# Half of the adaLN modulation computed between the attention heads, query projections first, and the tile sums of stick-breaking on GpSimd

## Chip, cores and metric

One Trainium2 chip, all 8 cores, each running the same program on its own queries: 128 prompt tokens with a halo of two, and one sample token. The metric is the device time of the slowest core, in microseconds.

## Reference

```
mod = silu(c) @ w_ada + b_ada                      # 1024 -> 6*1024
sh1, sc1, g1, sh2, sc2, g2 = split(mod, 6)
h = x * (1 + sc1) + sh1
fq, fk, fv, fg, sq, sk, sv, xr, xg = split(h @ w_in)
logf = log_sigmoid(fg + b_fgate); f_cum = cumsum(concat(past_logf, logf))
fox = softmax(fq fk^T * scale + f_cum_q - f_cum_k, causal) @ fv
z = sq sk^T * scale                                # stick breaking, kpos < qpos
log_fail = log_sigmoid(-z); tail = reverse_cumsum(log_fail) - log_fail
sb = exp(log_sigmoid(z) + tail) @ sv
lru = rg_lru(conv(xr)) * gelu(xg)
x = layer_norm(ALPHA * x + g1 * (concat(fox, sb, lru) @ w_out))
h2 = x * (1 + sc2) + sh2
ffn = (gelu(conv(h2 @ w_up_a)) * (h2 @ w_up_b)) @ w_down
y = layer_norm(ALPHA * x + g2 * ffn)
```

Everything is float32; the sample token also attends to 1024 cached rows, gathered by page.

## The kernel before

Weights stream through a ring of four 1 MB slots, and w_ada, in 24 units of 256 columns (1 MB each), through a ring of its own with three slots; SyncE issues both in one order. The eight ada units of sh1 and sc1 come first, interleaved with the projection of xr; the other sixteen are placed in the key projections, which also overlap the recurrent branch on VectorE and ScalarE. After the keys come queries and gate (131 columns wide), then the values in 24 tiles, then twelve heads in a software pipeline, alternately stick-breaking and forgetting, then w_out, the layer norm and the FFN. An ada unit is eight matmuls into four groups of 32 partitions, a copy by ScalarE, two transposes by TensorE, and a reduction and adds by VectorE. The sample token's cached pages use the memory of the ada ring, so their gathers start once the last ada unit is used, and GpSimd's product with the query starts after the query projections. In a stick-breaking head TensorE needs the stick terms and then their sums over the tiles that follow.

Of the kernel before, what the change touches and what calls it, by code (L numbers as in the profile page):

```python
# [12 lines left out]
P = 128  # L13
# [7 lines left out]
SMP = SEQ  # L21
# [55 lines left out]
UNITS = [("k", g) for g in range(3)] + [("q", g) for g in range(3)] + [("g", 0)] + [("v", g) for g in range(3)] + [("out", g) for g in range(4)]  # L77
UNITS += [("up", 0), ("up", 1)]
for _g in range(FT // 2):
# [4 lines left out]
PROJ = [("x", 0), ("x", 1), ("k", 0), ("k", 1), ("r", 0), ("i", 0), ("k", 2), ("k", 3), ("r", 1), ("i", 1), ("k", 4), ("k", 5),  # L84
        *(("q", t) for t in range(6)), ("g", 0), ("g", 1)]
# [4 lines left out]
ADA_IN = {("k", 0): range(8, 12), ("k", 1): range(12, 16), ("k", 3): range(16, 20), ("k", 5): range(20, 24)}  # L90

SAMPLE_PE = {3: (4, 0), 4: (5, 0), 6: (4, 1), 7: (5, 1)}
SAMPLE_DVE = {1: (6, 0), 5: (7, 0), 8: (7, 1)}
SAMPLE_ACT = {3: 0, 6: 1}
# [7 lines left out]
def hybrid_core(nc, i, o):  # L102
    with ExitStack() as ctx:
# [16 lines left out]
        c_in = sb("c_in", [P, KT, 2])  # L120
# [41 lines left out]
        hT = area_h[:].rearrange("p (k n) -> p k n", k=KT)  # L162

# [32 lines left out]
        ident_full, x_weights, ada_mm, ada_out, ada_tr = [sem(n) for n in ("ident_full", "x_weights", "ada_mm", "ada_out", "ada_tr")]  # L196
        smp_out = sem("smp_out")
# [26 lines left out]
        def unit_done(kind, g):  # L224

            return w_used, UNIT_AT[kind, g] + 1
# [33 lines left out]
        DEC = ps[:, 6, 96:384]  # L260

# [3 lines left out]
        def _(sp):  # L265
            def load(n):
                kind, g = UNITS[n]
                if n >= NW:

                    sp.wait_ge(w_used, n - NW + 1)  # L270
                size = KT * (v_cols(g) if kind == "v" else UC)
                sp.dma_start(ring[:, n % NW, 0:size], i["w_" + kind][g]).then_inc(w_full[n % NW], 16)
# [9 lines left out]
            sp.dma_start(ident, i["con"][:, CON["ident"]]).then_inc(ident_full, 16)  # L282
# [20 lines left out]
            for n in range(NW + 2, len(UNITS)):  # L303
                load(n)
# [9 lines left out]
        def _(pool):  # L314
# [18 lines left out]
            pool.wait_ge(ada_mm, len(ADA))  # L333
# [3 lines left out]
            pool.wait_ge(proj_out, PROJ_AT["k", 5] + 1)  # L337
            g.dma_start(o["k"], kT[:, :, SEQ - P:SMP + 1]).then_inc(kept, 16)
# [15 lines left out]
        def _(dve):  # L354
# [13 lines left out]
            step(v.tensor_tensor(c_act[:], c_act[:], c_in[:], ALU.mult))  # L368
# [10 lines left out]
            def take_mod(n):  # L379

                group = ADA[n]
                m = slice(2 * group, 2 * group + 2)
                bias = v_of("b_ada")[:, m].rearrange("p (m c) -> p m c", c=1).to_broadcast([P, 2, 2])
                dve.wait_ge(ada_tr, n + 1)
                parts = ps[:, 7, 0:UC].rearrange("p (m j c) -> p m c j", m=2, j=4)[:, :, 0:2]
# [3 lines left out]
                if group // 4 in (1, 4):  # L389
                    step(v.tensor_scalar(mod[:, m], mod[:, m], 1.0, None, ALU.add))  # L390
                dve.sem_inc(mod_ready, 1)

            dve.wait_ge(vec_full, 16)
            for q in range(4):
# [11 lines left out]
            dve.wait_ge(con_full, 16)  # L406
            v.tensor_copy(ident_b[:], ident)
            step(v.tensor_copy(mask_b[:].rearrange("p t q -> p (t q)"), con[:, CON["foxneg"].start:CON["sbneg"].stop]))


# [45 lines left out]

            conv(0)
            for n in (*ADA_IN["k", 0], *ADA_IN["k", 1]):
                take_mod(n)
            conv(1)  # L460
            recur(0)
            for n in ADA_IN["k", 3]:
                take_mod(n)
            recur(1)
            for n in ADA_IN["k", 5]:
                take_mod(n)
            dve.sem_inc(lru_done, 1)
            dve.wait_ge(proj_out, len(PROJ))
            step(v.tensor_tensor(mix[:, 2 * WT:2 * WT + LT], mix[:, 2 * WT:2 * WT + LT], xg[:], ALU.mult))

            dve.wait_ge(qb_mm, 1)
            v.tensor_copy(q_bc[:], ps[:, 6:8, 0:W]).then_inc(qb_out, 1)
# [119 lines left out]

            def head_scores(s):
                kind, h = HEADS[s]
                if kind == "s":
                    dve.wait_ge(qk_mm, s + 1)
                    for piece, sl in reversed(score_banks(s)):
                        v.tensor_scalar(shaped(stick, sl), piece, BIG, None, ALU.min).then_inc(clipped, 1)
                    return
# [3 lines left out]
            def head_stick(s):  # L603
# [11 lines left out]
            between = {1: [(sample, 0)], 5: [(sample, 1, 0)], 7: [(sample, 1, 1)], 9: [(sample_values, 0), (forget_gates, 0)],  # L615
                       11: [(forget_gates, 1)], 13: [(forget_gates, 2), (sample, 2)], 17: [(sample_values, 1), (sample, 3)],
                       19: [(sample, 4)], 21: [(sample, 5), (head_scores, 0)], 23: [(head_stick, 0)]}
# [42 lines left out]
            for s in range(NH + 2):  # L660
                if s == 1:
                    sample_values(2)
                if s in SAMPLE_DVE:
                    sample(*SAMPLE_DVE[s])
# [38 lines left out]
            dve.wait_ge(kept, 32)  # L703
            scale2, shift2 = mod[:, 4 * KT:5 * KT], mod[:, 3 * KT:4 * KT]
# [59 lines left out]
        def _(act):  # L764
# [10 lines left out]
            a.activation(c_act[:], c_in[:], ACT.Sigmoid).then_inc(c_sig, 1)  # L775
# [50 lines left out]
            def sample_copy(u):  # L826
                act.wait_ge(*unit_done("v", u))
# [40 lines left out]
            between = {10: [forget_logs, sample_logs], 20: [sample_exponentials]}  # L868
            for n in range(0, 3 * TT, 2):
                u, t = n // TT, n % TT  # L870
                if n and t == 0:
                    sample_copy(u - 1)
# [5 lines left out]
                for do in between.get(n, ()):  # L878
                    do()
            head_first(0)  # L880
            sample_copy(2)
# [14 lines left out]
            for s in range(NH + 1):  # L896
                if 1 <= s < NH:
                    head_first(s)
                if s >= 1:
                    head_exp(s - 1)  # L900
                if s in SAMPLE_ACT:

                    kind = SAMPLE_ACT[s]
                    act.wait_ge(d_pv_mm, kind + 1)
                    a.activation(q_bc[:, kind], ps[:, 6, 0:W], ACT.Copy).then_inc(d_pv_out, 1)
# [42 lines left out]
        def _(pe):  # L948
# [18 lines left out]
            def ada_turn(n):  # L967
# [3 lines left out]
                for m in range(2):  # L971
                    last = nc.tensor.transpose(ps[:, 7, m * P:m * P + P], ada_rows[:, n % 2, m * P:m * P + P], ident)  # L972
# [15 lines left out]
            pe.wait_ge(ident_full, 16)  # L988
# [7 lines left out]
            pe.wait_ge(con_full, 16)  # L996

            for n, (kind, t) in enumerate(PROJ):
                b = 3 * (n % 2)
# [44 lines left out]
            def sample(n, kind=0):  # L1044
# [14 lines left out]
                if n == 3:  # L1059
                    pe.wait_ge(d_tot, 1)  # L1060
                    mm(DEC[:, 56:56 + H], ones, d_h[:, 4], start=True, stop=True).then_inc(d_tot_mm, 1)
# [36 lines left out]
            pe.wait_ge(mod_ready, len(ADA))  # L1098
            pe.wait_ge(proj_out, len(PROJ))

            for t in range(2 * WT):
                last = mm(ps[:, 6 + t // WT, t % WT * P:t % WT * P + P], q_smp[:, t:t + 1].to_broadcast([P, P]), ident, start=True, stop=True)
            last.then_inc(qb_mm, 1)
            between = {8: [(sample_sums, 0)], 10: [(sample, 0)], 13: [(gate_sums,)], 16: [(sample_sums, 1), (sample, 1)], 18: [(sample, 2)],
                       21: [(scores, 0)]}
            for n in range(3 * TT):
# [7 lines left out]
                if t == TT - 1:  # L1114

                    pe.wait_ge(*((qb_out, 1), (d_top_ready, 1), (d_zt, 1))[u])
                    for k in range(KT):
                        j = k % 4 * 32
# [263 lines left out]
```

## Time and profile before

| | |
|---|---|
| time, median of 3 | 545.67 us (545.64 to 550.31) |
| profiled execution | 547.9 us, span of its slowest core 546.1 us |
| spans of the 8 cores | 546.1, 545.9, 544.6, 537.3, 543.8, 535.1, 535.4, 541.9 us |
| PE busy | 492.4 us, 90% of the span |
| DVE, ACT, POOL busy | 193.6, 130.5, 22.6 us |
| read from HBM | 87.10 MB |

PE is TensorE, PEld its weight loads, DVE VectorE, ACT ScalarE, POOL GpSimd, SP SyncE. Busy shares are of the span of the slowest core. Which idle time of TensorE counts is read from what ended it; a lower granted clock makes the same matmuls longer.

### The profile page before, as it was taken

The numbers are of one execution on the slowest core, as the hardware profiler recorded it, in microseconds if no ns is written. First come the engines' busy times: TensorE is split into PE (matmuls) and PEld (weight loads), VectorE is DVE, ScalarE is ACT, GpSimd is POOL, SyncE is SP. The second block draws the span as 40 slices with busy tenths as digits, with TensorE's granted clock in tenths as the row PEclk, the third lists the DMA queues.
The fourth block names the chain that finished last, engine by engine and source line by source line (L and its number), as shares of the span: only waits on it lengthen the run. The fifth ranks groups of instructions, "written<-read, shape, count | busy, mean of one in ns | idle before, by whom it ended". The sixth has DMA issues, their size and how long they took to land.

```text
span 546.1 us, 8183 instructions; the slowest of 8 cores (535.1 to 546.1 us)
## 1 busy us (share of the span) xinstructions
PE 492.4 (90%) x3457; PEld 401.9 (74%) x3457; DVE 193.6 (35%) x517; ACT 130.5 (24%) x306; POOL 22.6 (4%) x16
## 2 busy tenths in 40 slices
PE   2689989999999849999999899998969999999990
PEld 1355545665665848888888887887959999999980
DVE  1124500471340004632113668785374212221242
ACT  1113301441620401001002554552022111111121
POOL 2000000000001007210000000000000000000000
PEclk9999989999999969999999999998989999999996
DMA  8999987706611996071200300000537999999902
GB/s 231 330 320 330 337 303 223 217 22 200 187 45 42 277 153 208 1 234 74 78 0 1 106 2 2 1 1 1 178 131 194 292 285 286 290 301 289 289 17 39
DMA packets 13716, 89.01 MB, mean 163 GB/s; under 512 B 1712, under 2 KB 3008, under 8 KB 3440
## 3 DMA queue, kind: packets, MB, share of 16 engines
q1 hardware_dynamic: 12816, 81.33, 50.2%
q0 software_dynamic: 864, 7.17, 4.3%
q8 instruction: 27, 0.44, 0.3%
q14 instruction: 9, 0.07, 0.1%
HBM read 87.10 MB, written 1.39 MB: 162 GB/s over the span
## 4 chain that ended last, share of the span: by engine, by line
PE 74%; DMA 14%; DVE 5%; ACT 4%; issue 1%; SPq 0%; DVEq 0%; ACTq 0%
PE ps L1112 15%; PE ps L1228 15%; PE ps L1018 15%; PE ps L1238 7%; DMA ada_ring<-in_w_ada 7%; DMA ring<-in_w_g 4%; PE ps L964 3%; DMA area_k<-in_w_x 3%; PE ps L1209 3%; PE ps L1092 2%; PE ps L982 2%; PE ps L1139 1%; PE ps L1160 1%; PE ps L1020 1%; PE ps L1143 1%; ACT area_p L862 1%
## 5 line engine op out<-in xcount | busy, mean ns | idle before, releaser
L1018 PE MATMUL ps<-area_h,ring 128*128 128x342 f32 x288 | 91.0, 460 | 0.2
L1228 PE MATMUL ps<-area_k,ring 128*128 128x133 f32 x704 | 85.6, 282 | 3.4 <-DVE area_k L719 3.4
L1228 PEld LDWEIGHTS ps<-area_k,ring 128*128 128x128 f32 x704 | 84.0, 194 | 4.2 <-issue 3.6
L1112 PE MATMUL ps<-ring,area_h 128*128 128x256 f32 (+1 forms) x384 | 85.7, 382 | 0.0
L1112 PEld LDWEIGHTS ps<-ring,area_h 128*128 128x128 f32 x384 | 72.2, 190 | 11.1 <-issue 0.8
L1018 PEld LDWEIGHTS ps<-area_h,ring 128*128 128x128 f32 x288 | 52.3, 191 | 30.1 <-issue 7.5
L1238 PE MATMUL ps<-area_h,ring 128*128 128x131 f32 x352 | 41.0, 274 | 0.0
L386 DVE TENSOR_REDUCE mod<-ps 128x4 f32<-128x16 f32 x24 | 4.2, 175 | 102.9 <-PE ps L972 102.9
L1238 PEld LDWEIGHTS ps<-area_h,ring 128*128 128x128 f32 x352 | 40.2, 189 | 0.0
L964 PE MATMUL ps<-ada_ring,c_wide 128*32 128x256 f32 x384 | 28.3, 416 | 12.7 <-DMA con<-in_con 8.9
L982 PE MATMUL ps<-area_h,area_k 128*128 128x342 f32 x96 | 32.7, 494 | 5.2 <-DMA area_k<-in_w_x 3.8
L733 DVE TENSOR_SCALAR area_p<-area_v,vec 128x131 f32<-128x131 f32 x22 | 6.4, 289 | 82.5 <-ACT area_v L927 82.5
L982 PEld LDWEIGHTS ps<-area_h,area_k 128*128 128x128 f32 x96 | 19.2, 207 | 17.3 <-issue 6.2
L964 PEld LDWEIGHTS ps<-ada_ring,c_wide 128*32 128x32 f32 x384 | 10.7, 115 | 27.1 <-issue 18.4
L781 ACT ACTIVATE ada_rows<-ps 128x256 f32<-128x256 f32 x24 | 9.2, 382 | 88.7 <-PE ps L964 88.7
L925 ACT ACTIVATE area_v<-ps,vec 128x2 f32<-128x2 f32 x22 | 5.8, 263 | 96.2 <-PE ps L1228 96.2
L1092 PE MATMUL ps<-qz,area_k 128*128 128x130 f32 x192 | 25.7, 284 | 0.0
L1020 PE MATMUL ps<-area_h,ring 128*128 128x131 f32 x128 | 17.2, 301 | 8.7 <-DMA ring<-in_w_g 8.7
L1092 PEld LDWEIGHTS ps<-qz,area_k 128*128 128x128 f32 x192 | 23.4, 191 | 1.7 <-issue 1.1
L1020 PEld LDWEIGHTS ps<-area_h,ring 128*128 128x128 f32 x128 | 17.0, 215 | 9.1 <-issue 8.9
L624 DVE TENSOR_SCALAR area_v<-ps,vec 128x256 f32<-128x256 f32 x12 | 5.8, 482 | 45.1 <-PE ps L1112 45.1
L877 ACT ACTIVATE area_v<-ps,vec 128x256 f32<-128x256 f32 x12 | 5.7, 473 | 49.1 <-PE ps L1112 49.1
(241 smaller groups left out, 531.8 us busy)
## 6 DMA issues: line engine op xcount, KB each, us to landing
ada_ring<-in_w_ada SPq DMA_DIRECT2D x24, 1024.0 KB, 8.3
ring<-in_w_up SPq DMA_DIRECT2D x22, 1024.0 KB, 7.1
ring<-in_w_down SPq DMA_DIRECT2D x11, 1024.0 KB, 7.2
area_h<-in_x SPq DMA_DIRECT2D x4, 1026.0 KB, 14.2
ring<-in_w_out SPq DMA_DIRECT2D x4, 1024.0 KB, 8.7
ring<-in_w_k SPq DMA_DIRECT2D x3, 1024.0 KB, 19.5
ring<-in_w_q SPq DMA_DIRECT2D x3, 1024.0 KB, 7.0
ring<-in_w_v SPq DMA_DIRECT2D x2, 1024.0 KB, 23.2
```

What stands on the lines that cost most here:

```text
L624: v.tensor_scalar(vals[:, t, u * UC:u * UC + UC], bank[:, 0:UC], v_of("valid")[:, t:t + 1], None, ALU.mult).then_inc(v_dve, 1)
L733: step(v.tensor_scalar(u, ua[:, p, 2:NX], wc[:, 2 * FT + p:2 * FT + p + 1], None, ALU.mult))
L781: a.activation(ada_rows[:, n % 2], ps[:, 6, 0:UC], ACT.Copy).then_inc(ada_out, 1)
L964: last = mm(ps[j:j + 32, 6, 0:UC], c_wide[:, k].rearrange("p a c -> p (a c)"), w[:, k], start=k < 4, stop=k >= 4, skip_group_check=True)
L982: last = mm(ps[:, 3 * t + c, 0:CH], x_w[:, k, t * P:t * P + P], hT[:, k, c * CH:c * CH + CH], start=k == 0, stop=k == KT - 1)
L1018: last = mm(ps[:, b + c, 0:CH], w[:, k, half:half + P], hT[:, k, c * CH:c * CH + CH], start=k == 0, stop=k == KT - 1)
L1020: last = mm(ps[:, b, 0:NO], w[:, k, half:half + P], hT[:, k, OWN:SMP + 1], start=k == 0, stop=k == KT - 1)
L1092: last = mm(score(s, t), kT[:, tile, t * P:t * P + P], qz[:, head], start=t % 3 == 0, stop=True, skip_group_check=True)
L1112: last = mm(ps[:, n % 6, 0:v_cols(u)], hT[:, k, t * P:t * P + P], w[:, k], start=k == 0, stop=k == KT - 1)
L1209: last = mm(out_bank(m), w[:, k, m % 2 * P:m % 2 * P + P], mix[:, k], start=k == WT and m < KT - 1, stop=k == WT - 1, skip_group_check=True)
L1228: last = mm(ps[:, 3 + p % 4, j * NX:j * NX + NX], w[:, k, j * P:j * P + P], h2[:, k], start=k == 0, stop=k == KT - 1)
L1238: last = mm(ps[:, m // 3, m % 3 * NG:m % 3 * NG + NG], w[:, k, m * P:m * P + P], gated[:, p], start=p == 0 and m % 3 == 0, stop=p == FT - ...
```

## The change

Twelve of the 24 ada units stay ahead of the heads: eight with the projection of xr, as before, and four in the first key tile (before: four each in four key tiles). The other twelve are streamed into the memory of h once the values are done and are computed by TensorE between the parts of the heads, from the fourth iteration of the head loop on; VectorE adds their bias in one operation at the start of the output projection. The turn of a unit is now a matmul with a selecting matrix of two columns in place of a transpose, and one add takes the result. Queries and gate go ahead of the keys; the sample's query broadcast follows the second key tile, and its key products, sums over pages and log gates run beside the keys. The sample's value rows are computed two tiles or more before the end of a ring slot's use or just behind it, and its steps are placed earlier. GpSimd, no longer VectorE, adds the stick sums over later tiles. The identity is loaded with the other constants, after the first weights.

```diff
-UNITS = [("k", g) for g in range(3)] + [("q", g) for g in range(3)] + [("g", 0)] + ...
+UNITS = [("q", g) for g in range(3)] + [("g", 0)] + [("k", g) for g in range(3)] + ...
-PROJ = [("x", 0), ("x", 1), ("k", 0), ("k", 1), ("r", 0), ("i", 0), ("k", 2), ("k", 3), ("r", 1), ("i", 1), ("k", 4), ("k", 5),
-        *(("q", t) for t in range(6)), ("g", 0), ("g", 1)]
+PROJ = [("x", 0), ("x", 1), *(("q", t) for t in range(6)), ("g", 0), ("g", 1),
+        ("k", 0), ("k", 1), ("r", 0), ("i", 0), ("k", 2), ("k", 3), ("r", 1), ("i", 1), ("k", 4), ("k", 5)]
-ADA_IN = {("k", 0): range(8, 12), ("k", 1): range(12, 16), ("k", 3): range(16, 20), ("k", 5): range(20, 24)}
+NEARLY = 12
+LATE = len(ADA) - NEARLY
+NB = 4
+ADA_IN = {("k", 0): range(NF, NEARLY)}
+FIRST_FILL = 4
+SECOND_FILL = (11, 12)
+        late_w = area_h[:, 0:NB * KT * UC].rearrange("p (b k n) -> p b k n", b=NB, k=KT)
 # SyncE
-            sp.dma_start(con[:, P:NCON], i["con"][:, P:NCON]).then_inc(con_full, 16)
+            for n in range(NW):
+                load(n)
             ada_load(NF)
             ada_load(NF + 1)
+            load(UNIT_AT["k", 0])
+            ada_load(NF + 2)
             sp.dma_start(gate_w[:], i["gate_w"]).then_inc(gate_full, 16)
-            for n in range(NW):
+            sp.dma_start(con[:], i["con"]).then_inc(con_full, 16)
+            load(UNIT_AT["k", 1])
+            load(UNIT_AT["k", 2])
+            ada_load(NF + 3)
+            for n in range(UNIT_AT["v", 0], UNIT_AT["up", 0]):
                 load(n)
-            for n in range(NF + 2, len(ADA)):
-                ada_load(n)
-                if n in (18, 22):
-                    load(NW + (18, 22).index(n))
+            sp.wait_ge(*unit_done("v", 2))
+            for n in range(LATE):
+                if n >= NB:
+                    sp.wait_ge(late_mm, n - NB + 1)
+                sp.dma_start(late_w[:, n % NB], i["w_ada"][ADA[NEARLY + n]].rearrange("p (k n) -> p k n", k=KT)).then_inc(late_full[n % NB], 16)
 # GpSimd
-            pool.wait_ge(ada_mm, len(ADA))
+            pool.wait_ge(ada_mm, NEARLY)
+            for n in range(H):
+                pool.wait_ge(stick_ready, n + 1)
+                if n:
+                    pool.wait_ge(mid_mm, 2 * n - 1)
+                step(g.tensor_tensor(later[:, TT - 3], stick[:, TT - 2], stick[:, TT - 1], ALU.add))
+                for t in range(TT - 4, -1, -1):
+                    step(g.tensor_tensor(later[:, t], later[:, t + 1], stick[:, t + 1], ALU.add))
+                pool.sem_inc(later_ready, 1)
 # VectorE
-                step(v.tensor_reduce(mod[:, m], parts, AX.X, ALU.add))
-                step(v.tensor_tensor(mod[:, m], mod[:, m], bias, ALU.add))
+                v.tensor_tensor(mod[:, m], ps[:, 7, 0:4].rearrange("p (m c) -> p m c", m=2), bias, ALU.add).then_inc(mod_ready, 1)
-                step(v.tensor_tensor(later[:, TT - 3], stick[:, TT - 2], stick[:, TT - 1], ALU.add))
-                for t in range(TT - 4, -1, -1):
-                    step(v.tensor_tensor(later[:, t], later[:, t + 1], stick[:, t + 1], ALU.add))
-                dve.sem_inc(later_ready, 1)
 # TensorE
-                    last = nc.tensor.transpose(ps[:, 7, m * P:m * P + P], ada_rows[:, n % 2, m * P:m * P + P], ident)
+                    last = mm(ps[:, 7, 2 * m:2 * m + 2], ada_rows[:, n % 2, m * P:m * P + P], sel, start=True, stop=True)
+            def late_turn(n):
+                pe.wait_ge(late_out, n + 1)
+                for m in range(2):
+                    last = mm(late_turned[:, 4 * n + 2 * m:4 * n + 2 * m + 2], ada_rows[:, (n + 1) % 2, m * P:m * P + P], sel, start=True, stop=True)
+                last.then_inc(late_tr, 1)
+            def fill():
+                nonlocal filled
+                n = filled
+                if n:
+                    late_turn(n - 1)
+                else:
+                    pe.wait_ge(d_pair_ready, 2)
+                pe.wait_ge(late_full[n % NB], 16 * (n // NB + 1))
+                for k in range(KT):
+                    j = k % 4 * 32
+                    last = mm(late_rows[j:j + 32], c_wide[:, k].rearrange("p a c -> p (a c)"), late_w[:, n % NB, k], start=k < 4, stop=k >= 4, skip_group_check=True)
+                last.then_inc(late_mm, 1)
+                filled += 1
             for s in range(NH + 2):
                 if 1 <= s <= NH and HEADS[s - 1][0] == "f":
+                    if s >= FIRST_FILL:
+                        fill()
                     turn(s - 1)
                 if 1 <= s < NH:
                     scores(s)
...
                 if 1 <= s <= NH:
+                    if s >= FIRST_FILL and HEADS[s - 1][0] == "s":
+                        fill()
                     middle(s - 1)
+                if s in SECOND_FILL or s > NH:
+                    fill()
                 if s >= 2:
                     values(s - 2)
...
```

## Rows read from the trace of the kernel before

**Rows 1.** What TensorE waited for, from 185 to 215 us and from 58 to 82 us:
```profile
engine line waited for: us in total, times, longest us
PE ps L1020 <- DMA ring<-in_w_g: 8.7, 1, 8.7
...
PE ps L964 <- DMA ada_ring<-in_w_ada: 2.6, 1, 2.6
```

**Rows 2.** Busy time by window: PE, PEld, DVE, ACT, POOL; PEclk, DMA share, GB/s.
```profile
190.00:200.00 10.00, 1.88 (x9) 1.91 (x10) 0.00 (x0) 1.35 (x2) 0.00 (x0) 0.65 1.04 178
200.00:210.00 10.00, 9.54 (x54) 8.86 (x54) 1.39 (x2) 1.85 (x3) 2.35 (x1) 0.84 0.92 240
...
360.00:380.00 20.00, 16.77 (x168) 14.95 (x168) 13.76 (x27) 9.15 (x17) 0.00 (x0) 0.93 0.00 1
```

**Rows 3.** TensorE's waits from 300 to 380 us, the heads, and VectorE's and GpSimd's adds:
```profile
PE ps L1139 <- DVEq L608: 2.0, 4, 0.7
PE ps L1128 <- DVE key_max L601: 1.8, 2, 1.0
PE ps L1149 <- DVE neg_max L636: 1.7, 3, 1.2
PE ps L1160 <- ACT area_p L893: 1.5, 1, 1.5
...
L611 DVE TENSOR_TENSOR area_p<-area_p 128x130 f32<-128x130 f32 x30 | 8.8, 295 | 1.0
L343 POOL TENSOR_TENSOR ada_ring<-ada_ring,q_bc 128x3072 f32<-128x3072 f32 x2 | 13.3, 6683 | 26.7 <-DVE q_bc L472 26.7
```

More of the change, by code:

```diff
@@ L76 @@
 NF = len(ADA_FIRST)
-UNITS = [("k", g) for g in range(3)] + [("q", g) for g in range(3)] + [("g", 0)] + [("v", g) for g in range(3)] + [("out", g) for g in range(4)]
+UNITS = [("q", g) for g in range(3)] + [("g", 0)] + [("k", g) for g in range(3)] + [("v", g) for g in range(3)] + [("out", g) for g in range(4)]
 UNITS += [("up", 0), ("up", 1)]
@@ L88 @@
 NH = len(HEADS)
[L90 to L94 removed]
+NEARLY = 12
+LATE = len(ADA) - NEARLY
+NB = 4
+ADA_IN = {("k", 0): range(NF, NEARLY)}
+SAMPLE_V = (6, 14, 18)
+FIRST_FILL = 4
+SECOND_FILL = (11, 12)
 def v_cols(u):
@@ L119, in hybrid_core @@
         gate_w = sb("gate_w", [P, 2 * LT, P])
-        c_in = sb("c_in", [P, KT, 2])
+        c_in = sb("c_in", [P, KT + 1, 2])
         c_act = sb("c_act", [P, KT, 2])
@@ L162, in hybrid_core @@
         hT = area_h[:].rearrange("p (k n) -> p k n", k=KT)
+        sel = c_in[:, KT]
+        late_w = area_h[:, 0:NB * KT * UC].rearrange("p (b k n) -> p b k n", b=NB, k=KT)
         pages = ada_ring[:].rearrange("p a m -> p (a m)")[:, 0:2 * NPG * W].rearrange("p (a n w) -> p a n w", a=2, w=W)
@@ L195, in hybrid_core @@
         a_full = [sem("a_full%d" % n) for n in range(NA)]
-        ident_full, x_weights, ada_mm, ada_out, ada_tr = [sem(n) for n in ("ident_full", "x_weights", "ada_mm", "ada_out", "ada_tr")]
-        smp_out = sem("smp_out")
+        late_full = [sem("late_full%d" % n) for n in range(NB)]
+        late_mm, late_out, late_tr, late_mod = [sem(n) for n in ("late_mm", "late_out", "late_tr", "late_mod")]
+        x_weights, ada_mm, ada_out, ada_tr = [sem(n) for n in ("x_weights", "ada_mm", "ada_out", "ada_tr")]
+        smp_mm, smp_out = sem("smp_mm"), sem("smp_out")
         c_sig, c_ready, x_kept, mod_ready = [sem(n) for n in ("c_sig", "c_ready", "x_kept", "mod_ready")]
@@ L224, in unit_done @@
         def unit_done(kind, g):
-            return w_used, UNIT_AT[kind, g] + 1
+            if kind == "v":
+                return v_mm, TT * (g + 1)
+            n = UNIT_AT[kind, g]
+            return w_used, sum(1 for other, _ in UNITS[:n + 1] if other != "v")
         def proj_done(n):
@@ L260, in hybrid_core @@
         DEC = ps[:, 6, 96:384]
+        late_rows = ps[:, 6, 0:UC]
+        late_turned = ps[:, 6, UC:UC + 4 * LATE]
         block = ctx.enter_context(nc.Block())
@@ L268, in load @@
                 if n >= NW:
-                    sp.wait_ge(w_used, n - NW + 1)
+                    sp.wait_ge(*unit_done(*UNITS[n - NW]))
                 size = KT * (v_cols(g) if kind == "v" else UC)
@@ L291, in _ @@
                     ada_load(2 * q + 3)
-            sp.dma_start(con[:, P:NCON], i["con"][:, P:NCON]).then_inc(con_full, 16)
+            for n in range(NW):
+                load(n)
             ada_load(NF)
             ada_load(NF + 1)
+            load(UNIT_AT["k", 0])
+            ada_load(NF + 2)
             sp.dma_start(gate_w[:], i["gate_w"]).then_inc(gate_full, 16)
-            for n in range(NW):
-                load(n)
-            for n in range(NF + 2, len(ADA)):
-                ada_load(n)
-                if n in (18, 22):
-                    load(NW + (18, 22).index(n))
-            for n in range(NW + 2, len(UNITS)):
+            sp.dma_start(con[:], i["con"]).then_inc(con_full, 16)
[3 more added lines that the diff above has]
+            for n in range(UNIT_AT["v", 0], UNIT_AT["up", 0]):
+                load(n)
+            sp.wait_ge(*unit_done("v", 2))
[3 more added lines that the diff above has]
+                sp.dma_start(late_w[:, n % NB], i["w_ada"][ADA[NEARLY + n]].rearrange("p (k n) -> p k n", k=KT)).then_inc(late_full[n % NB], 16)
+            for n in range(UNIT_AT["up", 0], len(UNITS)):
                 load(n)
@@ L346, in _ @@
                 gather(page_rows[:, kind], i["cache_v"][kind], page_full[2 + kind])
+            pool.wait_ge(proj_out, PROJ_AT["k", 5] + 1)
+            g.dma_start(o["k"], kT[:, :, SEQ - P:SMP + 1]).then_inc(kept, 16)
             pool.wait_ge(v_act, TT * 3 // 2)
@@ L367, in _ @@
             dve.wait_ge(c_sig, 1)
-            step(v.tensor_tensor(c_act[:], c_act[:], c_in[:], ALU.mult))
+            step(v.tensor_tensor(c_act[:], c_act[:], c_in[:, 0:KT], ALU.mult))
             v.tensor_copy(c_wide[:], c_act[:].rearrange("p k (a c) -> p k a c", a=1).to_broadcast([P, KT, 16, 2])).then_inc(c_ready, 1)
@@ L384, in take_mod, with take_late @@
                 dve.wait_ge(ada_tr, n + 1)
-                parts = ps[:, 7, 0:UC].rearrange("p (m j c) -> p m c j", m=2, j=4)[:, :, 0:2]
-                step(v.tensor_reduce(mod[:, m], parts, AX.X, ALU.add))
-                step(v.tensor_tensor(mod[:, m], mod[:, m], bias, ALU.add))
-                if group // 4 in (1, 4):
-                    step(v.tensor_scalar(mod[:, m], mod[:, m], 1.0, None, ALU.add))
-                dve.sem_inc(mod_ready, 1)
+                v.tensor_tensor(mod[:, m], ps[:, 7, 0:4].rearrange("p (m c) -> p m c", m=2), bias, ALU.add).then_inc(mod_ready, 1)
+                dve.wait_ge(mod_ready, n + 1)
+            def take_late():
+                m = slice(2 * NEARLY, 2 * len(ADA))
+                bias = v_of("b_ada")[:, m].rearrange("p (m c) -> p m c", c=1).to_broadcast([P, 2 * LATE, 2])
+                dve.wait_ge(late_tr, LATE)
+                v.tensor_tensor(mod[:, m], late_turned.rearrange("p (m c) -> p m c", c=2), bias, ALU.add).then_inc(late_mod, 1)
+                dve.wait_ge(late_mod, 1)
             dve.wait_ge(vec_full, 16)
+            for m in (KT, 4 * KT):
+                last = v.tensor_scalar(v_of("b_ada")[:, m:m + KT], v_of("b_ada")[:, m:m + KT], 1.0, None, ALU.add)
+            step(last)
             for q in range(4):
@@ L455, in recur @@
                 step(v.tensor_copy(mix[:, 2 * WT + t], a2[:, t, OWN:SMP + 1]))
[L457 to L472, printed above, removed]
             def sample_values(u):
@@ L591, in sample @@
                         dve.sem_inc(d_done, 1)
+            conv(0)
+            for n in ADA_IN["k", 0]:
+                take_mod(n)
+            conv(1)
+            dve.wait_ge(qb_mm, 1)
+            v.tensor_copy(q_bc[:], ps[:, 6:8, 0:W]).then_inc(qb_out, 1)
+            recur(0)
+            sample(1, 0)
+            sample(1, 1)
+            dve.wait_ge(proj_out, PROJ_AT["k", WT - 1] + 1)
+            sample(0)
+            recur(1)
+            dve.sem_inc(lru_done, 1)
+            dve.wait_ge(con_full, 16)
+            v.tensor_copy(ident_b[:], ident)
+            v.tensor_copy(mask_b[:].rearrange("p t q -> p (t q)"), con[:, CON["foxneg"].start:CON["sbneg"].stop])
+            dve.wait_ge(proj_out, PROJ_AT["g", 1] + 1)
+            step(v.tensor_tensor(mix[:, 2 * WT:2 * WT + LT], mix[:, 2 * WT:2 * WT + LT], xg[:], ALU.mult))
             def head_scores(s):
@@ L596, in head_scores @@
                     dve.wait_ge(qk_mm, s + 1)
+                    if s:
+                        dve.wait_ge(later_ready, s // 2)
                     for piece, sl in reversed(score_banks(s)):
@@ L608, in head_stick @@
                 dve.sem_inc(stick_ready, 1)
-                step(v.tensor_tensor(later[:, TT - 3], stick[:, TT - 2], stick[:, TT - 1], ALU.add))
-                for t in range(TT - 4, -1, -1):
-                    step(v.tensor_tensor(later[:, t], later[:, t + 1], stick[:, t + 1], ALU.add))
-                dve.sem_inc(later_ready, 1)
-            between = {1: [(sample, 0)], 5: [(sample, 1, 0)], 7: [(sample, 1, 1)], 9: [(sample_values, 0), (forget_gates, 0)],
-                       11: [(forget_gates, 1)], 13: [(forget_gates, 2), (sample, 2)], 17: [(sample_values, 1), (sample, 3)],
-                       19: [(sample, 4)], 21: [(sample, 5), (head_scores, 0)], 23: [(head_stick, 0)]}
+            between = {9: [(sample_values, 0), (forget_gates, 0)], 11: [(forget_gates, 1)], 13: [(forget_gates, 2), (sample, 2)],
+                       15: [(sample, 3)], 17: [(sample_values, 1), (sample, 4)], 19: [(sample, 5)],
+                       21: [(sample_values, 2), (sample, 6), (head_scores, 0)], 23: [(sample, 7, 0), (head_stick, 0)]}
             for n in range(1, 3 * TT, 2):
@@ L660, in _ @@
             for s in range(NH + 2):
[L661 to L664, printed above, removed]
+                if s == 3:
+                    sample(7, 1)
                 if 1 <= s <= NH and HEADS[s - 1][0] == "f":
@@ L703, in _ @@
             dve.wait_ge(kept, 32)
+            take_late()
             scale2, shift2 = mod[:, 4 * KT:5 * KT], mod[:, 3 * KT:4 * KT]
@@ L774, in _ @@
             act.wait_ge(c_full, 16)
-            a.activation(c_act[:], c_in[:], ACT.Sigmoid).then_inc(c_sig, 1)
+            a.activation(c_act[:], c_in[:, 0:KT], ACT.Sigmoid).then_inc(c_sig, 1)
             def ada_copy(n):
@@ L826, in sample_copy @@
             def sample_copy(u):
-                act.wait_ge(*unit_done("v", u))
+                act.wait_ge(smp_mm, u + 1)
                 a.activation(smp_rows[:, u, 0:v_cols(u)], ps[:, 6, 0:v_cols(u)], ACT.Copy).then_inc(smp_out, 1)
@@ L867, in _, with pv_rows @@
             act.wait_ge(lru_done, 1)
-            between = {10: [forget_logs, sample_logs], 20: [sample_exponentials]}
+            def pv_rows(kind):
+                act.wait_ge(d_pv_mm, kind + 1)
+                a.activation(q_bc[:, kind], ps[:, 6, 0:W], ACT.Copy).then_inc(d_pv_out, 1)
+            between = {0: [(sample_logs,)], 6: [(sample_copy, 0)], 10: [(forget_logs,)], 14: [(sample_copy, 1)],
+                       18: [(sample_copy, 2), (sample_exponentials,)], 22: [(pv_rows, 0)]}
             for n in range(0, 3 * TT, 2):
                 u, t = n // TT, n % TT
-                if n and t == 0:
-                    sample_copy(u - 1)
                 act.wait_ge(v_mm, n + 1)
@@ L877, in _ @@
                 a.activation(vals[:, t, u * UC:u * UC + UC], bank[:, 0:UC], ACT.Identity, scale=v_of("valid")[:, t:t + 1]).then_inc(v_act, 1)
-                for do in between.get(n, ()):
-                    do()
+                for do, *args in between.get(n, ()):
+                    do(*args)
             head_first(0)
-            sample_copy(2)
             def head_exp(s):
@@ L894, in head_exp, with late_copy @@
                 last.then_inc(soft_ready, 1)
-            for s in range(NH + 1):
+            copied = 0
+            def late_copy():
+                nonlocal copied
+                copied += 1
+                act.wait_ge(late_mm, copied)
+                a.activation(ada_rows[:, copied % 2], late_rows, ACT.Copy).then_inc(late_out, 1)
+            for s in range(NH + 2):
                 if 1 <= s < NH:
                     head_first(s)
-                if s >= 1:
+                if s == 1:
+                    pv_rows(1)
+                if s >= FIRST_FILL:
+                    late_copy()
+                if 1 <= s <= NH:
                     head_exp(s - 1)
[L901 to L905, printed above, removed]
+                if s in SECOND_FILL:
+                    late_copy()
             def deviation(done):
@@ L995, in _, with queries_wide @@
                 do(*args)
-            pe.wait_ge(con_full, 16)
+            def queries_wide():
+                pe.wait_ge(con_full, 16)
+                pe.wait_ge(mod_ready, NEARLY)
+                pe.wait_ge(proj_out, PROJ_AT["q", 5] + 1)
+                for t in range(2 * WT):
+                    last = mm(ps[:, 6 + t // WT, t % WT * P:t % WT * P + P], q_smp[:, t:t + 1].to_broadcast([P, P]), ident, start=True, stop=True)
+                last.then_inc(qb_mm, 1)
             for n, (kind, t) in enumerate(PROJ):
+                if (kind, t) == ("r", 0):
+                    queries_wide()
                 b = 3 * (n % 2)
@@ L1051, in sample @@
                     pe.wait_ge(d_top_ready, 1)
+                    pe.wait_ge(smp_out, 2)
                     nc.tensor.transpose(DEC[0:H, 64:64 + P], d_h[:, 1], ident).then_inc(d_tr_mm, 1)
@@ L1060, in sample @@
                     pe.wait_ge(d_tot, 1)
+                    pe.wait_ge(smp_out, 3)
                     mm(DEC[:, 56:56 + H], ones, d_h[:, 4], start=True, stop=True).then_inc(d_tot_mm, 1)
@@ L1096, in scores, with sample_v @@
                 last.then_inc(qk_mm, 1)
-            pe.wait_ge(mod_ready, len(ADA))
-            pe.wait_ge(proj_out, len(PROJ))
[L1101 to L1105, printed above, removed]
+            def sample_v(u):
+                w = unit("v", u)
+                pe.wait_ge(*((qb_out, 1), (d_top_ready, 1), (d_zt, 1))[u])
+                for k in range(KT):
+                    j = k % 4 * 32
+                    last = mm(ps[j:j + 32, 6, 0:v_cols(u)], hT[:, k, SMP:SMP + 1].to_broadcast([P, 32]), w[:, k], start=k < 4, stop=k >= 4, skip_group_check=True)
+                last.then_inc(smp_mm, 1)
+            pe.wait_ge(proj_out, len(PROJ))
+            between = {6: [(sample_v, 0)], 8: [(sample_sums, 0)], 10: [(sample, 0)], 13: [(gate_sums,)], 14: [(sample_v, 1)], 15: [(sample, 1)],
+                       16: [(sample_sums, 1), (sample, 2)], 18: [(sample_v, 2)], 20: [(sample_sums, 2), (sample, 3)], 21: [(scores, 0)],
+                       22: [(sample, 4, 0)], 23: [(sample, 5, 0)]}
             for n in range(3 * TT):
@@ L1113, in _ @@
                 last.then_inc(v_mm, 1)
[L1114 to L1118, printed above, removed]
-                        last = mm(ps[j:j + 32, 6, 0:v_cols(u)], hT[:, k, SMP:SMP + 1].to_broadcast([P, 32]), w[:, k], start=k < 4, stop=k >= 4, skip_group_check=True)
-                    last.then_inc(w_used, 1)
                 for do, *args in between.get(n, ()):
@@ L1166, in values @@
                 last.then_inc(pv_mm, 1)
+            filled = 0
+            def late_turn(n):
[11 more added lines that the diff above has]
+                pe.wait_ge(late_full[n % NB], 16 * (n // NB + 1))
+                for k in range(KT):
+                    j = k % 4 * 32
+                    last = mm(late_rows[j:j + 32], c_wide[:, k].rearrange("p a c -> p (a c)"), late_w[:, n % NB, k], start=k < 4, stop=k >= 4, skip_group_check=True)
+                last.then_inc(late_mm, 1)
+                filled += 1
             for s in range(NH + 2):
                 if 1 <= s <= NH and HEADS[s - 1][0] == "f":
+                    if s >= FIRST_FILL:
+                        fill()
                     turn(s - 1)
@@ L1172, in _ @@
                     scores(s)
-                if s == 0:
-                    sample_sums(2)
-                    sample(3)
+                if s == 1:
+                    sample(4, 1)
+                if s == 2:
+                    sample(5, 1)
                 if 1 <= s <= NH:
+                    if s >= FIRST_FILL and HEADS[s - 1][0] == "s":
+                        fill()
                     middle(s - 1)
+                if s in SECOND_FILL or s > NH:
+                    fill()
                 if s >= 2:
                     values(s - 2)
-                if s in SAMPLE_PE:
-                    sample(*SAMPLE_PE[s])
             pe.wait_ge(pv_out, NH - 1)
@@ L1203, in _ @@
                 w = begin("out", g)
+                if g == 1:
+                    late_turn(LATE - 1)
+                if g == KT // 2 - 1:
+                    pe.wait_ge(late_mod, 1)
                 for k in mix_order:
@@ L1334 @@
     vec[:, VEC["b_fgate"]] = a["b_fgate"][0]
+    pick = (np.arange(P)[:, None] % 32 == np.arange(2)).astype(np.float32)
     maps = []
```

13 lines of the change are left out of this document (3 added, 10 removed).

## The prediction
> TensorE bounds this kernel: it is busy 492.4 of 546.1 us, and its work hardly changes, since twelve ada units only move from the keys into the heads. What can be won is idle time and lost clock.
>
> The largest piece is the 8.7 us in which TensorE waits for the gate weights, behind sixteen ada units on one DMA stream [rows 1]. With queries and gate first and only four ada units in the keys, 12 MB leave that stretch and the wait should vanish, as should the 2.6 us wait for an ada unit in the first key tile [rows 1]. Both come with a lower granted clock: 0.65 and 0.84 in the two windows around the gate wait [rows 2]; with 9.54 us busy at 0.84 and 1.88 at 0.65 that is some 2 us, and I estimate 1 us more at the smaller gap. Together 14.3 us.
>
> In the heads TensorE waits 2.0 + 1.8 + 1.7 + 1.5 = 7.0 us [rows 3]. The fills stand ahead of the waits for the key maximum, for the stick and for the last values, but only from the fourth iteration; I count 4 us of 7, and 1 us of clock, which was 0.93 over the last 20 us [rows 2].
>
> Against it: GpSimd adds six tiles per stick head. One add is 295 ns on VectorE; by GpSimd's 6.68 us for 3072 columns its 130 columns cost 0.28 us plus a start that no row shows [rows 3]. If a chain takes 3 us, TensorE stalls about 1 us in the two heads without fills, 2 us in all. The keys now end directly before the values, whose start waits for ScalarE's last copy: 1 us.
>
> Sum: 14.3 + 5 - 3 = 16.3, so about 529 us.
>
> The strongest way to end slower: GpSimd's adds cost over 1 us each and hold up VectorE's adds, which share the head's chain; then each of six stick heads stalls TensorE 4 us, and 24 us eat the gain: 553 us.
>
> I predict 529 us, 8 times in 10 between 522 and 539; faster by over 1% 0.88, within 1% 0.07, slower by over 1% 0.05.

## The result

| | before | after |
|---|---|---|
| time, median | 546.02 us (4 runs) | 530.69 us |
| ratio after/before | | 0.9691, 95% interval 0.9626 to 0.9756 |
| profiled execution / span of its slowest core | 547.9 / 546.1 us | 531.04 / 529.3 us |
| spans of the 8 cores | 535.1 to 546.1 us | 525.1 to 529.3 us |
| PE busy | 492.4 us (90%) | 490.8 us (93%) |
| POOL busy | 22.6 us | 39.3 us |

One of the four executions after the change took 618.45 us, with a granted clock of 0.81 to 0.84 on the four cores of one die; the median counts it, while every ratio here is taken over the undisturbed executions alone and so is not the quotient of two medians.

By the medians the change took 15.3 us off the slowest core. The mean of the eight spans fell by 14.1 us, from 541.3 to 527.1; before, the cores differed by 11 us, afterwards by 4. TensorE's busy time hardly changed.

What TensorE waited for in the whole execution after (the list of waits; us in total, times, longest), which answers to [rows 1] and [rows 3]:

```profile
PE ps L1006 <- DMA ada_ring<-in_w_ada: 11.0, 2, 8.4
PE ps L1310 <- DVE area_k L748: 3.9, 3, 2.9
PE ps L1024 <- DMA area_k<-in_w_x: 3.4, 1, 3.4
PE ps L1193 <- POOLq L378: 2.1, 5, 1.0
PE ps L1275 <- ACT area_k L952: 1.9, 2, 1.0
PE ps L1169 <- ACT area_k L839: 1.1, 1, 1.1
PE ps L1014 <- ACT ada_rows L810: 1.0, 2, 0.5
PE ps L1144 <- ACT area_p L922: 0.9, 1, 0.9
PE ps L1199 <- DVE neg_max L666: 0.6, 1, 0.6
...
```

The wait for the gate weights is gone. Both ada waits of the first row lie in the first 60 us, where the DMA engines are busy 96% of the time before and 95% after. In the heads, the waits for the key maximum and for the last exponentials are gone; a new one, for GpSimd's sums, is there (L1193). The start of the values waits 1.1 us for ScalarE (L1169).

The same, by stage. The rows are busy time by window: PE, PEld, DVE, ACT, POOL, then PEclk, DMA share, GB/s. First the kernel before on its slowest core: all projections after that of xr, then values, then heads:

```profile
61.20:206.30 145.10, 133.17 (x741) 86.23 (x742) 36.54 (x79) 38.53 (x61) 2.79 (x3) 0.95 0.63 177
...
206.40:297.30 90.90, 90.90 (x462) 78.27 (x460) 28.87 (x71) 10.09 (x28) 15.28 (x4) 1.00 0.26 84
297.30:381.10 83.80, 76.32 (x771) 67.14 (x770) 60.56 (x129) 40.90 (x90) 0.62 (x1) 0.98 0.06 19
```

The same three stages of the kernel after, on its slowest core:

```profile
63.70:177.20 113.50, 112.30 (x533) 77.57 (x531) 52.39 (x64) 32.63 (x49) 17.62 (x6) 1.00 0.43 144
177.20:271.80 94.60, 94.60 (x499) 79.82 (x500) 14.22 (x64) 12.15 (x31) 0.87 (x1) 1.00 0.12 38
271.80:365.80 94.00, 89.39 (x968) 74.78 (x966) 48.96 (x85) 43.59 (x100) 16.89 (x37) 1.00 0.44 151
```

The projections and the values are taken from their first matmul on; the heads begin where the last value tile ends and last until the first matmul of w_out. The first fence is of core 0, the second of core 3. The projections lost 31.6 us and 208 matmul records; values and heads together gained 13.9 us. TensorE's idle time fell from 11.9 to 1.2 us in the projections, and from 7.5 to 4.6 us in the heads.

### The profile page after: what moved, and what is told of

The parts are those of the page before. It is cut to its first block, busy times and chain, and to the rows that moved or that the text cites. A ratio compares the mean times of both kernels' runs of the same rounds, so it can differ in the third digit from the quotient of the medians.

```text
span 529.3 us, 8206 instructions; the slowest of 8 cores (525.1 to 529.3 us)
## 1 busy us (share of the span) xinstructions
PE 490.8 (93%) x3505; PEld 405.9 (77%) x3505; DVE 180.7 (34%) x440; ACT 129.4 (24%) x306; POOL 39.3 (7%) x52
## 4 chain that ended last, share of the span: by engine, by line
PE 81%; DMA 6%; ACT 4%; DVE 3%; POOL 3%; issue 1%; SPq 0%; DVEq 0%; POOLq 0%; ACTq 0%
PE ps L1169 16%; PE ps L1068 16%; PE ps L1310 15%; PE ps L1320 7%; DMA ada_ring<-in_w_ada 6%; PE ps L1024 4%; PE ps L1291 3%; PE ps L1070 3%; PE ps L1144 3%; POOL area_p L377 2%; PE ps L1006 2%; PE ps L1193 2%; PE ps L1237 1%; ACT area_p L891 1%; ACT area_p L892 1%; PE ps L1210 1%
## 5 line engine op out<-in xcount | busy, mean ns | idle before, releaser
L1310 PE MATMUL ps<-area_k,ring 128*128 128x133 f32 x704 | 84.2, 279 | 3.9 <-DVE area_k L748 3.9
L1169 PE MATMUL ps<-ring,area_h 128*128 128x256 f32 (+1 forms) x384 | 86.5, 383 | 1.1 <-ACT area_k L839 1.1
L1310 PEld LDWEIGHTS ps<-area_k,ring 128*128 128x128 f32 x704 | 82.7, 192 | 4.7 <-issue 3.3
L1068 PE MATMUL ps<-area_h,ring 128*128 128x342 f32 x288 | 85.4, 453 | 0.1
L1169 PEld LDWEIGHTS ps<-ring,area_h 128*128 128x128 f32 x384 | 71.9, 190 | 13.8 <-issue 1.9
L1068 PEld LDWEIGHTS ps<-area_h,ring 128*128 128x128 f32 x288 | 53.8, 189 | 28.9 <-issue 1.6
L1320 PE MATMUL ps<-area_h,ring 128*128 128x131 f32 x352 | 41.0, 274 | 0.0
L1320 PEld LDWEIGHTS ps<-area_h,ring 128*128 128x128 f32 x352 | 40.2, 189 | 0.0
L1006 PE MATMUL ps<-ada_ring,c_wide 128*32 128x256 f32 x192 | 15.4, 447 | 11.1 <-DMA ada_ring<-in_w_ada 11.0
L414 DVE TENSOR_TENSOR mod<-ps,vec 128x4 f32<-128x4 f32 x12 | 1.9, 162 | 65.7 <-PE ps L1014 65.7
L1006 PEld LDWEIGHTS ps<-ada_ring,c_wide 128*32 128x32 f32 x192 | 5.6, 121 | 16.2 <-issue 11.6
L839 ACT ACTIVATE area_k<-ps 128x1026 f32<-128x1026 f32 x6 | 6.1, 1023 | 44.4 <-PE ps L1068 44.4
L810 ACT ACTIVATE ada_rows<-ps 128x256 f32<-128x256 f32 x12 | 4.6, 381 | 47.5 <-PE ps L1006 47.5
```

Source lines behind the costliest of these rows:

```text
L1006: last = mm(ps[j:j + 32, 6, 0:UC], c_wide[:, k].rearrange("p a c -> p (a c)"), w[:, k], start=k < 4, stop=k >= 4, skip_group_check=True)
L1068: last = mm(ps[:, b + c, 0:CH], w[:, k, half:half + P], hT[:, k, c * CH:c * CH + CH], start=k == 0, stop=k == KT - 1)
L1169: last = mm(ps[:, n % 6, 0:v_cols(u)], hT[:, k, t * P:t * P + P], w[:, k], start=k == 0, stop=k == KT - 1)
L1310: last = mm(ps[:, 3 + p % 4, j * NX:j * NX + NX], w[:, k, j * P:j * P + P], h2[:, k], start=k == 0, stop=k == KT - 1)
L1320: last = mm(ps[:, m // 3, m % 3 * NG:m % 3 * NG + NG], w[:, k, m * P:m * P + P], gated[:, p], start=p == 0 and m % 3 == 0, stop=p == FT - ...
```

## What held up the gate weights: the two traces

The DMA issues of the kernel before between 170 and 206 us, on its slowest core, core 0 (operation, count, KB each, us to landing):

```profile
ring<-in_w_v SPq DMA_DIRECT2D x2, 1024.0 KB, 23.2
ring<-in_w_v SPq DMA_DIRECT2D x1, 1048.0 KB, 23.4
ring<-in_w_g SPq DMA_DIRECT2D x1, 1024.0 KB, 19.3
ring<-in_w_out SPq DMA_DIRECT2D x1, 1024.0 KB, 10.4
o_k<-area_k POOLq DMA_DIRECT2D x1, 387.0 KB, 23.8
ada_ring<-in_cache_k_fox,idx POOLq DMA_INDIRECT x1, 8.6
ada_ring<-in_cache_k_sb,idx POOLq DMA_INDIRECT x1, 18.5
```

and the DMA share there (the last two columns are DMA share and GB/s):

```profile
170.00:175.00 5.00, 5.00 (x31) 2.91 (x32) 0.34 (x2) 0.49 (x2) 0.00 (x0) 1.00 0.01 3
175.00:180.00 5.00, 5.00 (x28) 3.78 (x28) 0.34 (x2) 1.30 (x2) 1.92 (x2) 1.00 0.60 170
180.00:185.00 5.00, 5.00 (x47) 5.00 (x46) 0.00 (x0) 1.81 (x9) 0.87 (x1) 1.00 1.02 281
...
190.00:195.00 5.00, 0.00 (x0) 0.00 (x0) 0.00 (x0) 1.35 (x2) 0.00 (x0) 0.79 1.07 235
```

DMA was idle just before: the gate load had not been held back by modulation weights. It was issued at 178.7 us, when the last key tile freed its slot, 3.6 us after GpSimd had issued the gathers of cached keys, which waited for the last ada unit. Three value loads and the key store followed. The 1 MB took 19.3 us to land.

That gives theory A: the wait was a collision of loads at the end of the keys. Rival B is the prediction's own reading, that 12 MB of modulation weights in front of the gate load caused it. Rival C: the order of projections is what removes the wait. For the sums over later tiles, theory D says that GpSimd's chain of six adds is longer than the TensorE work that hides it, rival E that the freed VectorE time is a gain.

## Experiments

**Gathers later.** On the kernel before:

```diff
             pool.wait_ge(ada_mm, len(ADA))
+            pool.wait_ge(proj_out, PROJ_AT["g", 0])
             for kind in range(2):
                 gather(page_rows[:, kind], i["cache_k"][kind], page_full[kind])
```

> The kernel before with one edit: GpSimd issues the two gathers of cached keys only once the six query tiles are out (before: as soon as the last modulation unit was used), so 1 MB of gate weights and the cached pages no longer load at the same time. Nothing else changes; the sixteen modulation units stay in the keys. Theory A (the gate weights are late because their ring slot comes free at the end of the keys and their load then shares the DMA engines with the gathers, the key store and three value loads; it took 19.3 us to land): the 8.7 us wait falls under 1 us, the granted clock stays at 1.00 there, and the time falls by 8 to 11 us, to 535 to 538, less what the later products cost VectorE in the values. Rival B (the gate weights are late because sixteen modulation units stand ahead of them on the same DMA stream, as the prediction had it): the wait stays near 8 us and the time at 546.

Measured: 535.24 us against 545.38, ratio 0.9837 (0.9800 to 0.9873). The DMA issues of its core 0 from 170 to 215 us:

```profile
ring<-in_w_v SPq DMA_DIRECT2D x2, 1024.0 KB, 6.4
...
ring<-in_w_g SPq DMA_DIRECT2D x1, 1024.0 KB, 5.0
...
ada_ring<-in_cache_k_fox,idx POOLq DMA_INDIRECT x1, 12.2
ada_ring<-in_cache_k_sb,idx POOLq DMA_INDIRECT x1, 17.6
```

The gate load lands in 5.0 us and no wait for it is left in the list of waits. The values take 91.0 us for 90.9, so the later products cost nothing. One line gives 10.1 us, with all sixteen modulation units still in the keys: rival B falls. A holds, with one limit: the store of the keys (387 KB) stands behind the gathers in GpSimd's program and moved with them, from 180.05 to 189.44 us. The two were not separated; the gathers move some 3.1 MB, eight times as much. The three value loads are not the cause, since they still follow 3.6 us behind the gate load.

**Order alone.** The kernel before with queries and gate first; sixteen ada units stay in the keys:

```diff
-PROJ = [("x", 0), ("x", 1), ("k", 0), ("k", 1), ("r", 0), ("i", 0), ...
+PROJ = [("x", 0), ("x", 1), *(("q", t) for t in range(6)), ("g", 0), ("g", 1), ("k", 0), ("k", 1), ...
 # UNITS in the same order; SyncE: the four query and gate units, ada 8 and 9, k0, ada 10, gate_w, con, k1, then the rest
 # VectorE: its copies of the constants behind the keys, as in the change
```

> The kernel before with queries and gate ahead of the keys, and the loads put in that order; all 24 modulation units stay ahead of the heads (sixteen in four key tiles), and the sums of later tiles stay on VectorE. Theory A (a gate load that collides with the gathers): the gate weights are loaded some 100 us before the gathers, so the wait goes with the order alone; the projections lose 10 to 13 us, and the time is 533 to 537, within 6 us of the changed kernel. Rival B (12 MB of modulation weights have to leave the stretch before the wait can go): the wait only moves to other weights of the keys or values, and at least 5 us of DMA waits stay between 60 and 210 us: 541 to 546.

Measured: 532.49 us, ratio 0.9767 (0.9744 to 0.9790). Between 61 and 215 us one wait of TensorE is left (core 0):

```profile
PE ps L1105 <- ACT area_k L814: 1.2, 1, 1.2
```

and the projections, core 0 (busy time by window, as above):

```profile
61.50:191.70 130.20, 128.81 (x741) 82.75 (x741) 37.16 (x81) 38.56 (x61) 2.79 (x3) 1.00 0.56 187
```

The same 741 records as before, in 130.2 us in place of 145.1: 10.5 us less idle and 4.4 us less busy, the latter with PEclk 1.00 for 0.95. Values (91.0) and heads (83.2 to 83.8 on seven of eight cores) are unchanged. Of the wait for a modulation unit, 2.6 us before, 1.7 us were left with the gathers held back, and none here. The modulation did not have to move for that.

**The change with its old order.** The changed kernel with keys first:

```diff
-PROJ = [("x", 0), ("x", 1), *(("q", t) for t in range(6)), ("g", 0), ("g", 1), ("k", 0), ...
+PROJ = [("x", 0), ("x", 1), ("k", 0), ("k", 1), ("r", 0), ("i", 0), ..., *(("q", t) for t in range(6)), ("g", 0), ("g", 1)]
 # TensorE and VectorE: the sample's query broadcast behind the projections, its key products and first sums back between the value tiles
-            between = {9: [(sample_values, 0), ...
+            between = {1: [(sample, 0)], 5: [(sample, 1, 0)], 7: [(sample, 1, 1)], 9: [(sample_values, 0), ...
```

> The changed kernel with its old order of projections: keys first, then queries and gate, and the sample's query broadcast, key products and first sums back in the values. Twelve modulation units still run between the heads, and the gathers of cached keys start after the twelfth unit, early in the keys. Theory A (collision): the gate weights load alone, in about 8 us, under 12 us or more of query tiles, so no wait for them comes back: 529 to 534, within 3 us of the changed kernel. Rival C (the order of the projections is what removed the wait): the wait of 4 to 9 us and its lower clock come back: 537 to 542.

Measured: 529.09 us, ratio 0.9704 (0.9682 to 0.9727); projections 113.3 us in the mean of the cores, as in the changed kernel (113.5). The gathers now follow the twelfth unit and are issued at 75.5 us, 80 us before the gate load (core 0), so the old order has no collision; the key store comes later, at 206.9 us. Rival C falls: either edit removes the collision, and the second adds nothing.

**Sums back on VectorE.** On the changed kernel:

```diff
                 dve.sem_inc(stick_ready, 1)
+                step(v.tensor_tensor(later[:, TT - 3], stick[:, TT - 2], stick[:, TT - 1], ALU.add))
+                for t in range(TT - 4, -1, -1):
+                    step(v.tensor_tensor(later[:, t], later[:, t + 1], stick[:, t + 1], ALU.add))
+                dve.sem_inc(later_ready, 1)
 # GpSimd: its loop over the heads taken out
```

> The changed kernel with the sums over later tiles back on VectorE, six adds of 0.29 us per stick head in place of GpSimd's six of about 0.5 us; all else as changed. Theory D (GpSimd's chain of 3.1 us is longer than the 2.06 + 0.39 us of TensorE work that hides it): the wait of 2.1 us for GpSimd in the trace goes, VectorE's own chain of 1.9 us is hidden, and the kernel is 1 to 2 us faster than the changed one, 529. Rival E (the freed VectorE time of 1.9 us in each stick head is part of the gain in the heads): TensorE's waits for the key maximum and the clamped scores come back, 2 to 4 us, and the kernel is slower than the changed one, 532 to 535.

Measured: 526.38 us, ratio to the kernel before 0.9653 (0.9629 to 0.9677). That interval and the changed kernel's overlap, so the stage says more: the heads take 90.5 us on seven of eight cores, against 94.0 to 95.2 with GpSimd; the eighth, core 6, took 94.5 us at a granted clock of 0.95 and is as slow in all as core 3. The heads of core 3 (busy time by window), and all that TensorE waited for in them:

```profile
269.50:360.00 90.50, 87.98 (x968) 74.43 (x966) 59.24 (x121) 43.64 (x100) 0.59 (x1) 1.00 0.51 157
...
PE ps L1137 <- ACT area_p L915: 0.9, 1, 0.9
PE ps L1192 <- DVE neg_max L659: 0.6, 1, 0.6
PE ps L1182 <- DVEq L631: 0.4, 1, 0.4
PE ps L1137 <- DVE area_v L647: 0.3, 1, 0.3
PE ps L1216 <- ACT ada_rows L928: 0.3, 1, 0.3
```

With the same 968 records as after, 2.5 us idle for 4.6 and 1.4 us less busy. The gain, 3.5 us, is larger than the 1 to 2 us that D expected; no wait for VectorE came back, so E falls here. The changed kernel's idle time in this stage has 2.1 us of waits for GpSimd; the 1.4 us of busy time belong to the same stalls, as the rows further down show.

**GpSimd's sums alone.** The kernel before with GpSimd adding the sums and no unit between the heads, the same edit as in the change:

```diff
+            for n in range(H):
+                pool.wait_ge(stick_ready, n + 1)
+                ...
+                pool.sem_inc(later_ready, 1)
 # VectorE: the four lines of its own sums taken out of head_stick
```

> The kernel before with one part of the change alone: GpSimd adds the sums over later tiles, six adds per stick head; no modulation unit runs between the heads. Theory D (a chain of 0.41 + 5 x 0.46 us plus the steps between them, 3.1 us, against 2.45 us of TensorE work that hides it; where no unit stood ahead of it in the changed kernel TensorE waited 0.96 us): TensorE waits 0.8 to 1.1 us for GpSimd in each of six stick heads, the heads grow by 4 to 6 us, and the time is 1.004 to 1.012 of the kernel before, 549 to 552. Rival E (1.9 us of VectorE freed in each stick head shortens its other waits, for the key maximum and the last exponentials, 3.3 us in all): the heads stay within 1 us of 83.9 us or shrink, and the time is 543 to 546.

This one ran on another chip, where the kernel before took 560.30 us, so only the ratio is compared: 563.78 us, 1.0072 (1.0050 to 1.0094), some 4 us. Four lines from the list of TensorE's waits on core 3 (span 552.2 us):

```profile
PE ps L1150 <- POOLq L358: 3.8, 4, 1.0
...
PE ps L1146 <- DVEq L619: 2.0, 4, 0.7
...
PE ps L1135 <- DVE key_max L612: 1.0, 1, 1.0
PE ps L1167 <- ACT area_p L900: 0.9, 1, 0.9
```

Against [rows 3] a wait of 3.8 us is new, 0.95 us in each of four stick heads, where D expected it in all six; those for the key maximum and for the last exponentials are 0.8 and 0.6 us shorter than the 1.8 and 1.5 us there, though on another chip and core. So E has at most a small part, and D the larger one. Without units in front the cost is 4 us, within D's range.

## Why the prediction was right

It forecast 529 us, from 522 to 539; the measured time was 530.69 us. Its sum held, but the cause that it gave for its largest term was wrong, one term was too small, and the errors of the terms nearly cancel: 12.9 us measured for 14.3 forecast, 6.1 for 5, and a loss of 3.5 for 2.

**The main cause of the outcome** is the end of a wait of 8.7 us (3.3 to 9.2 us on the eight cores) for the gate weights, with the lower clock that came with it. The load had collided with the gathers of the sample's cached keys. Holding back these gathers, and with them the smaller key store that GpSimd issues after them, by one wait in the kernel before gave 10.1 us (535.24 against 545.38 us) of the change's 15.3, and the 1 MB of gate weights then landed in 5.0 us in place of 19.3. Putting queries and gate first in the kernel before gave 12.9 us (532.49 us), with all 24 modulation units ahead of the heads. Either alone is enough: with the change's twelve late units but the keys first, the kernel took 529.09 us.

**The size of that term was right, its reason was not.** The prediction said that the weights waited behind sixteen modulation units on one DMA stream, and that 12 MB had to leave the stretch. The trace before shows DMA nearly idle from 170 to 175 us (share 0.01); the load was issued at 178.7 us, when its ring slot came free, with gathers already queued at 175. The last modulation unit mattered only because it released the gathers. With sixteen units left in the keys and the gathers held back, no wait for the gate weights remained. That the forecast change removed the wait all the same was luck: it was made to take 12 MB out of the way, and it also took the gathers away from the gate load. The prediction put 14.3 us on both DMA waits and their clock; with the order alone changed, the projections of core 0 fell from 145.1 to 130.2 us, by 14.9: 10.5 us of idle time and 4.4 us of busy time, at a granted clock of 1.00 for 0.95. The clock's share was sized at 3 us. In the mean of the eight cores the stage fell by 12.5 us, from 142.6 to 130.1, and the kernel's time by 12.9.

The Trainium skill, "DMA: Bandwidth & Descriptors", section "Queues, rings and completion order", says that each DMA engine takes turns between the queues that have work for it, a packet at a time. The trace agrees as far as it goes: the gate load, of SyncE's queue, took 19.3 us with GpSimd's gathers in flight and 5.0 us without.

**Moving the modulation into the heads** was forecast as work that stays, filling 4 of 7 us of waits and giving back 1 us of clock. The changed kernel with the sums on VectorE took 526.38 us, the kernel before with the order alone 532.49: 6.1 us. The two differ by the move and, beside it, by how a unit is turned and by where the sample's steps stand; no run separates these. By stage, the mean over the cores: 16.6 us left the projections (130.1 to 113.5), the values grew by 3.6 (91.0 to 94.6, as steps of the sample moved there as well), the heads by 7.6 (83.4 to 91.0). TensorE's idle time in the heads was 7.5 us before and 2.5 us there, and the granted clock 0.98 and 1.00, so most of the gain is idle time in the heads, as forecast. The step was right, and its 5 us a little small.

**GpSimd's sums** were the term that was too small, and the overlap behind it was wrong. The prediction took the chain for 3 us, which it is (0.41 + 5 x 0.46 us, and the steps between), but counted a stall only in the two heads without a unit in front, 2 us, and nothing in the other four. The changed kernel's rows show the stall in the last head without a unit in front and in the first with one, 0.96 and 0.29 us (timeline of core 3: start, duration, and in brackets the idle time before):

```profile
287.93 2.06 PE L1189 MATMUL ps<-area_p,con 128*128 128x130 f32 x16 [0.39 <-DVEq L642]
...
288.45 2.61 POOL L377 TENSOR_TENSOR area_p<-area_p 128x130 f32<-128x130 f32 x5
...
289.83 0.39 PE L1190 MATMUL ps<-area_p,con 128*128 128x130 f32 x2
...
291.17 1.61 PE L1193 MATMUL ps<-area_p,con 128*128 128x130 f32 x12 [0.96 <-POOLq L378]
...
303.13 2.62 POOL L377 TENSOR_TENSOR area_p<-area_p 128x130 f32<-128x130 f32 x5
303.29 2.06 PE L1189 MATMUL ps<-area_p,con 128*128 128x130 f32 x16
...
305.18 0.39 PE L1190 MATMUL ps<-area_p,con 128*128 128x130 f32 x2
...
305.86 1.61 PE L1193 MATMUL ps<-area_p,con 128*128 128x130 f32 x12 [0.29 <-POOLq L378]
...
318.51 2.06 PE L1189 MATMUL ps<-area_p,con 128*128 128x130 f32 x16
```

The same places of the changed kernel with the sums on VectorE (core 3):

```profile
285.44 2.06 PE L1182 MATMUL ps<-area_p,con 128*128 128x130 f32 x16 [0.39 <-DVEq L631]
...
299.65 2.06 PE L1182 MATMUL ps<-area_p,con 128*128 128x130 f32 x16
301.55 0.39 PE L1183 MATMUL ps<-area_p,con 128*128 128x130 f32 x2
301.77 1.51 PE L1186 MATMUL ps<-area_p,con 128*128 128x130 f32 x12
...
314.32 2.06 PE L1182 MATMUL ps<-area_p,con 128*128 128x130 f32 x16
```

GpSimd starts when VectorE has the stick terms. TensorE starts nine matmuls then or soon after, and is done with them in 2.3 us; a unit in front shortens the stall and does not end it. The waits are 0.96 us in one of the two heads without a unit, none in the other, and 0.28 or 0.29 in each of the four with one: 2.1 us, close to the 2 us forecast, but not where they were forecast.

They cost more than the list of waits says. From one stick head to the next it is 15.36 us at the 0.96 us wait and 15.22 at the first of 0.29, against 14.21 and 14.67 with the sums on VectorE: 1.15 and 0.55 us lost. Without a stall the last group of matmuls starts at 301.77 us, 0.17 before the record of the group ahead of it ends (301.94), and takes 1.51 us in place of 1.61; a stall loses both. Taken over the six heads that is 3.5 us, 2.2 of them in the four heads where the prediction had none. With the sums put back on VectorE the heads took 90.5 us for 94.0, and in the kernel before GpSimd's sums alone made the time 1.0072 times as long. Without this part the change would have been 3.5 us better by the heads' stage; the whole kernel took 4.3 us less by the medians, though the intervals of the two ratios overlap.

The start of the values waits 1.1 us for ScalarE's last key copy, where 1 us was forecast. The way to a slower kernel (GpSimd adds of over 1 us) did not come: the longest took 0.47 us.

## What to carry to other kernels

A wait for a DMA has to be read from its issue as well as its landing: if the engines were idle before the issue, what matters is what freed the buffer and what else started then, and moving the other load by one wait may do. Work moved into another stage's waits pays by the waits that stand behind it, not by its size: 16.6 us left the projections, 11.2 came back in values and heads, and TensorE's idle time in the heads fell by 5.0. Adds that move to a slower engine, on the chain to the bottleneck, are judged by their latency against the work that hides them; that the faster engine has less to do helps only if something waits for that engine. A short stall in TensorE's stream is priced by the start times of its matmuls in two kernels, since the listed wait can be half of what it costs (0.29 of 0.55 us here).

## What the hardware showed

GpSimd's add of 128x130 float32 took 0.41 to 0.47 us, VectorE's 0.295 us, 1.4 to 1.6 times as long. The Trainium skill, "GPSIMD Engine Reference", section 4.1, has VectorE for elementwise work, GpSimd being about 2 times slower with two inputs; the rows agree in direction, with a smaller factor at this size.

VectorE stood still on SBUF operands while GpSimd multiplied. In the changed kernel (timeline of core 3), a two-input operation that takes 1.23 us at its next turn lasted until after GpSimd's second product:

```profile
121.36 7.17 POOL L360 TENSOR_TENSOR ada_ring<-ada_ring,q_bc 128x3072 f32<-128x3072 f32 x1
...
121.90 7.72 DVE L473 TENSOR_TENSOR area_p<-area_p,area_v 128x1026 f32<-128x1026 f32 x1
...
149.24 1.23 DVE L473 TENSOR_TENSOR area_p<-area_p,area_v 128x1026 f32<-128x1026 f32 x1 [0.36 <-ACT area_p L843]
```

The product ends at 128.53 us and the operation 1.09 us later, at 129.62. The Trainium skill, "SBUF — State Buffer", section "SBUF: two separate sides", calls the port pair that the two engines share an exclusive lock, held for a whole instruction; these rows agree. VectorE's one-input operation before it, during GpSimd's first product, took 5.56 us where it takes 0.76 at its next turn. Here this cost TensorE nothing: it has no listed wait between 63.7 and 177 us.
